# Two layers with a mixture of experts: expert places ranked by token count, ten of sixteen of 64 tokens, two column groups of TensorE at once

### What does this kernel compute?

```python
def _moe(h, router_w, router_b, w_gate, w_up, w_down):
    s = jax.nn.sigmoid(jnp.einsum('btd,de->bte', h, router_w))
    sel = s + router_b
    # groups of 4 experts: the best group by the sum of its two largest, then the two best experts in it
    ...
    gates = jnp.sum(jax.nn.one_hot(top_idx, N_EXPERTS) * top_w[..., None], axis=-2)
    hid = jax.nn.silu(jnp.einsum('btd,edf->btef', h, w_gate)) * jnp.einsum('btd,edf->btef', h, w_up)
    hid = hid * gates[..., None]
    return jnp.einsum('btef,efd->btd', hid, w_down)
```

### Which lines change?

Places are now ranked by token count, and the code of the sixteen places is unrolled.

- Places 0, 1, 3, 6, 9 and 12 are wide (128 rows), the other ten narrow (64 rows). Experts 0 and 1 keep places 0 and 1; the four largest of the others take the other wide places. `x_slots` and `y_slots` shrink to 6 x 128 + 10 x 64 = 1408 rows, and the zero fill to 22 DMAs.
- VectorE ranks the experts: a key of 16 times the count and a tie-break, a comparison of all pairs (16x16), a sum. The rank gives the slot base. The flag now asks whether a wide count is over 128 or a narrow one over 64. `order_experts` inverts the rank into `expert_at`, the expert of each place, ahead of the branch.
- SP reads the expert of a place into a register and loads its units from there. The order within a place becomes gate 0, up 0, gate 1, up 1, down 0, down 1.
- In a narrow place, gate and up alternate record by record: gate's result goes to PSUM partitions 64 to 127 and up's to 0 to 63 of one bank, each from 64 stationary columns. The two halves of down alternate likewise. Its tokens lie as [2 halves x 64 tokens, 512], so four transposes turn them, and ACT copies one bank of x, half as much of the hidden layer and one bank of y.
- Token loads and result stores go as two DMAs each, of 2 KB rows. VectorE's product of a narrow place waits for the transposes of the place before.

```diff
-SMALL = 956 + 16 * 10 + 1024 + 16
-CAP = P
+SMALL = 956 + 16 * 5 + 1024 + 16
+CAP, NARROW = P, P // 2
+WIDE_AT = (0, 1, 3, 6, 9, 12)
+NARROW_AT = tuple(p for p in range(16) if p not in WIDE_AT)
+ORDER = WIDE_AT + NARROW_AT
+RANK_AT = tuple(ORDER.index(p) for p in range(16))
+ROW_AT = tuple(r * NARROW + min(r, len(WIDE_AT)) * (CAP - NARROW) for r in range(17))
+ROWS = ROW_AT[-1]
+BLANKS = ROWS * D // (P * 512)
+
+
+def narrow_banks():
+
+    out = {}
+    for p in NARROW_AT:
+        out[p] = 3 if out.get(p - 1) == 7 else 7
+    return out
+
+
+NARROW_BANK = narrow_banks()
 
 
...
+        x_slots = nc.dram_tensor("x_slots", [ROWS, D], F32)[:, :]
+        y_slots = nc.dram_tensor("y_slots", [ROWS, D], F32)[:, :]
         work = sb("work", [P, WORK])
 
...
-                with sp.Fori(1, E // 2) as r:
-                    for i in range(2 * RING):
-                        sp.wait_ge(free[i], r + (BASE[phase][i] + 1))
-                        sp.dma_start(slots[i], ws[r * (2 * RING) + (UNIT0[phase] + i)]).then_inc(loaded[i], 16)
+                sp.wait_ge(routed, 4 * layer + 4)
+                for p in range(2, E):
+                    so = p % 2 * RING
+                    expert = sp.value_load(expert_at[0:1, RANK_AT[p]:RANK_AT[p] + 1], min_val=0, max_val=E - 1)
+                    for i in (0, 2, 1, 3, 4, 5):
+                        sp.wait_ge(free[so + i], p // 2 + (BASE[phase][so + i] + 1))
+                        sp.dma_start(slots[so + i], ws[expert * RING + (UNIT0[phase] + i)])\
+                            .then_inc(loaded[so + i], 16)
...
+                def project_narrow(p, slot_behind):
+
+                    bk, x = bank[NARROW_BANK[p]], xg_narrow[p % 2]
+                    for k in range(KD):
+                        for kind in range(2):
+                            i = p % 2 * RING + 2 * kind + k // 4
+                            if k % 4 == 0:
+                                pe.wait_ge(loaded[i], p // 2 * 16 + 16 * (BASE[phase][i] + 1))
+                            w = slots[i].rearrange("p (k f) -> p k f", k=4)
+                            out = bk[NARROW:P] if kind == 0 else bk[0:NARROW]
+                            last = mm(out, x[:, k % 4, k // 4, :], w[:, k % 4, :], start=(k == 0), stop=(k == KD - 1))
+                            if k == 0 and kind == 0:
+                                last.then_inc(free[slot_behind], 1)
+                            if k == 3:
+                                last.then_inc(free[i], 1)
+                            if k == KD - 1:
+                                last.then_inc((gate_done, up_done)[kind], 1)
+
+                def turn_hidden(p, slots_behind):
+
+                    n = CAP if p in WIDE_AT else NARROW
+                    pe.wait_ge(hid_done, p + 1 + 48 * layer)
                     for j in range(DE // P):
-                        last = tr(bank[4][:, j * P:(j + 1) * P], hid1[:, j * P:(j + 1) * P], ident)
-                        if j == 0:
-                            last.then_inc(free[nx + 1 if more_gate else so + 3], 1)
+                        last = tr(bank[4][:, j * n:(j + 1) * n], hid1[0:n, j * P:(j + 1) * P], ident[0:n, 0:n])
+                        if j < len(slots_behind):
+                            last.then_inc(free[slots_behind[j]], 1)
                     last.then_inc(htr_done, 1)
-                    if more_x:
-                        pe.wait_ge(x_tok_loaded[n], ep * 16 + (16 + 112 * layer))
-                        for half in range(2):
-                            for j in range(4):
-                                last = tr(bank[half][:, j * P:(j + 1) * P],
-                                          x_tok[n][:, (4 * half + j) * P:(4 * half + j + 1) * P], ident)
-                            last.then_inc(x_turned, 1)
-                    for i in (4, 5):
-                        pe.wait_ge(loaded[so + i], ep * 16 + 16 * (BASE[phase][so + i] + 1))
-                    pe.wait_ge(hidT_done, ep * 2 + (n + 1) + 48 * layer)
-                    pe.wait_ge(p_y_read, ep * 4 + (2 * n + 1) + 33 * layer)
+
...
+                def down_narrow(p):
+
+                    so = p % 2 * RING
+                    for j in range(DE // P):
+                        for half in range(2):
+                            w = slots[so + 4 + j // 2].rearrange("p (k d) -> p k d", k=2)
+                            last = mm(bank[5][half * NARROW:(half + 1) * NARROW], hidT1[:, j * NARROW:(j + 1) * NARROW],
+                                      w[:, j % 2, half * 512:(half + 1) * 512], start=(j == 0), stop=(j == 3))
+                            if half == 1 and j == 1:
+                                last.then_inc(free[so + 4], 1)
+                            if j == 3:
+                                last.then_inc(down_done, 1)
...
+                for p in range(E):
+                    so, nx = p % 2 * RING, (p + 1) % 2 * RING
+                    behind = 1 if p == 0 else nx + 5
+                    if p in WIDE_AT:
+                        project_wide(p, 1, behind)
+                        behind = so + 3
+                    if p + 1 < E:
+                        pe.wait_ge(xg_read, 2 * p + 4 + 32 * layer)
+                        if p + 1 in WIDE_AT:
+                            pe.wait_ge(sg_done, p + 1 + 48 * layer)
+                            project_wide(p + 1, 0, behind)
+                            turn_hidden(p, (nx + 1,))
+                        else:
+                            project_narrow(p + 1, behind)
+                            turn_hidden(p, (nx + 1, nx + 3))
+                    else:
+                        turn_hidden(p, (behind,))
+                    if p + 2 < E:
+                        turn_x(p + 2)
+                    for i in (4, 5):
+                        pe.wait_ge(loaded[so + i], p // 2 * 16 + 16 * (BASE[phase][so + i] + 1))
+                    pe.wait_ge(hidT_done, p + 1 + 48 * layer)
+                    pe.wait_ge(p_y_read, 2 * p + 1 + 33 * layer)
+                    if p in WIDE_AT:
+                        down_wide(p)
+                    else:
+                        down_narrow(p)
...
+                def load_x(p):
+                    n = p % 2
                     for half in range(2):
-                        act.wait_ge(x_turned, count + half + 32 * layer)
-                        A(xg[n][:, 4 * half:4 * half + 4, :].rearrange("p a b -> p (a b)"), bk[half][:], ACT.Copy)\
-                            .then_inc(xg_read, 1)
-
-                def load_x(n, e):
-                    act.dma_start(x_tok[n], x_rows[e]).then_inc(x_tok_loaded[n], 16)
-
-                def silu(count):
-                    act.wait_ge(gate_done, count + 48 * layer)
-                    A(sg1, bank[2][:], ACT.Silu).then_inc(sg_done, 1)
-
-                def expert(ep, n, more_gate=True, more_x=True, more_load=True):
-                    if more_gate:
-                        act.wait_ge(hid_done, ep * 2 + (n + 1) + 48 * layer)
-                        silu(ep * 2 + (n + 2))
-                    act.wait_ge(htr_done, ep * 2 + (n + 1) + 48 * layer)
-                    A(hidT1, bank[4][:], ACT.Copy).then_inc(hidT_done, 1)
-                    if more_x:
-                        take_x(n, bank[0:2], ep * 4 + (2 * n + 5))
-                    if more_load:
-                        load_x(n, ep * 2 + (n + 4))
-                    act.wait_ge(y_tok_stored[n], ep * 16 + (16 + 144 * layer))
+                        src = x_rows[RANK_AT[p]][:, half * 512:(half + 1) * 512]
+                        if p in WIDE_AT:
+                            act.dma_start(x_tok[n][:, half * 512:(half + 1) * 512], src).then_inc(x_tok_loaded[n], 16)
+                        else:
+                            act.dma_start(x_tok[n][half * NARROW:(half + 1) * NARROW, 0:512], src)\
+                                .then_inc(x_tok_loaded[n], 16)
...
+                counts = bank[7][:, 64 + NT * E:64 + (NT + 1) * E]
+                L(STT(ex_key, counts, 16.0, cc("first"), ALU.mult, ALU.add))
+                L(TT(ex_cmp, bcm(ex_key, E), bc3(ex_key, E), ALU.is_gt))
+                L(V.tensor_reduce(ex_rank, ex_cmp, AX.X, ALU.add))
+                L(TS(ex_key, ex_rank, len(WIDE_AT) - 0.5, float(NARROW - CAP), ALU.is_le, ALU.mult))
+                L(TT(ex_key, counts, ex_key, ALU.add))
+                L(V.tensor_reduce(ex_most, ex_key, AX.X, ALU.max))
+                TS(flag[:, 0:1], ex_most, NARROW + 0.5, None, ALU.is_ge).then_inc(routed, 1)
+                L(TS(slot_base, ex_rank, float(CAP - NARROW), float((CAP - NARROW) * len(WIDE_AT)), ALU.mult, ALU.min))
+                L(STT(slot_base, ex_rank, float(NARROW), slot_base, ALU.mult, ALU.add))
+                dve.wait_ge(routed, 4 * layer + 2)
...
+            def order_experts(layer):
+
+                i16 = cc("i16")
+                L = line
+                L(TT(ex_cmp, bcm(ex_rank, E), bc3(ex_ids, E), ALU.is_equal))
+                L(TT(ex_cmp, ex_cmp, bcm(i16, E), ALU.mult))
```

(67 more changed lines are left out.)

132 lines of the change are left out of this document (65 added, 67 removed).

### What did one profiled run look like?

The page is one execution under the profiler, slowest core; times in us unless marked ns, Lnnn a source line. Parts: engine busy times, 40 slices in busy tenths (PEclk is TensorE's granted clock), DMA queues, the critical chain, the costliest instruction groups (busy, mean ns, idle before and its releaser), DMA issues.

```text
span 2170.6 us, 21539 instructions
## 1 busy us (share of the span) xinstructions
PE 1924.3 (89%) x7940; PEld 1217.6 (56%) x7940; DVE 562.0 (26%) x1265; ACT 477.2 (22%) x873; POOL 159.7 (7%) x188
## 2 busy tenths in 40 slices
PE   4899899979989988978999999588888789999994
PEld 2455688755568787546444444346666554444443
DVE  2573443436443342122000000163332220000002
ACT  1244221214441112011111111133331111111111
POOL 0010110100010120001000000104221010000001
PEclk8899778879988568987999999888999889999997
DMA  8122323302221443136788884400302548888732
GB/s 331 54 83 78 117 85 130 117 31 88 78 88 78 191 150 117 39 151 236 285 345 327 329 337 184 185 18 10 126 10 107 213 165 337 339 317 347 299 158 98
DMA packets 63242, 367.71 MB, mean 169 GB/s; under 512 B 7152, under 2 KB 7408, under 8 KB 26160
## 3 DMA queue, kind: packets, MB, share of 16 engines
q1 hardware_dynamic: 49328, 319.30, 37.3%
q10 hardware_dynamic: 10368, 34.61, 4.4%
q0 software_dynamic: 3456, 12.58, 1.6%
HBM read 339.71 MB, written 35.14 MB: 173 GB/s over the span
## 4 chain that ended last, share of the span: by engine, by line
PE 81%; DVE 10%; ACT 4%; issue 3%; DMA 2%; ACTq 0%; POOL 0%; DVEq 0%; SPq 0%; POOLq 0%
PE bank L854 20%; PE bank L889 11%; PE bank L634 9%; PE bank L735 4%; PE bank L794 4%; PE bank L719 4%; PE bank L1010 3%; PE bank L1076 2%; PE bank L743 2%; PE bank L582 2%; PE bank L567 1%; PE bank L1019 1%; PE bank L561 1%; PE bank L843 1%; DMA ring<-ws 1%
## 5 line engine op out<-in xcount | busy, mean ns | idle before, releaser
L634 PE MATMUL bank<-hT,ring 128*128 128x384 f32 x768 | 265.7, 505 | 15.2 <-issue 10.4
L854 PE MATMUL bank<-work 128*128 128x512 f32 x512 | 224.9, 592 | 0.0
L854 PE MATMUL bank<-ring,work 128*128 128x512 f32 x512 | 224.6, 592 | 0.0
L634 PEld LDWEIGHTS bank<-hT,ring 128*128 128x128 f32 x768 | 149.6, 198 | 122.9 <-issue 23.5
L1870 DVE TENSOR_TENSOR work<-bank,work 128x512 f32<-128x512 f32 x32 | 22.1, 692 | 695.7 <-PE bank L854 695.7
L854 PEld LDWEIGHTS bank<-work 128*128 128x128 f32 x512 | 97.4, 190 | 122.4 <-issue 122.4
L854 PEld LDWEIGHTS bank<-ring,work 128*128 128x128 f32 x512 | 97.2, 190 | 121.4 <-issue 121.4
L889 PE MATMUL bank<-work 128*128 128x512 f32 x256 | 115.5, 605 | 2.7 <-ACT work L1286 1.8
L889 PE MATMUL bank<-ring,work 128*128 128x512 f32 x256 | 114.0, 598 | 2.9 <-ACT work L1286 2.0
L1279 ACT ACTIVATE work<-bank 128x512 f32<-128x512 f32 x32 | 19.1, 598 | 403.9 <-PE bank L854 403.9
L1010 PE MATMUL bank<-hT,ring 128*128 128x384 f32 x256 | 92.8, 528 | 15.1 <-ACT work L1388 13.4
(11 more groups left out here) (323 smaller groups left out, 2371.5 us busy)
## 6 DMA issues: line engine op xcount, KB each, us to landing
ring<-ws SPq DMA_DIRECT2D x192, 1024.0 KB, 7.2
work<-ws SPq DMA_DIRECT2D x96, 1024.0 KB, 9.4
y_slots<-work ACTq DMA_DIRECT2D x32, 512.0 KB, 5.5
work<-x_slots ACTq DMA_DIRECT2D x28, 512.0 KB, 3.3
x_slots<-s_gla SPq DMA_DIRECT2D x32, 256.0 KB, 7.5
work<-lruw_in ACTq DMA_DIRECT2D x8, 256.0 KB, 2.8
xT<-x_in SPq DMA_DIRECT2D x1, 1536.0 KB, 8.2
y_out<-hT SPq DMA_DIRECT2D x4, 384.0 KB, 2.9
```

What stands on the lines that cost most here:

```text
L634: last = mm(bank[b % 2][:, 0:T], w[:, b % 2, k, :], hT[:, k, :], start=(k == 0), stop=(k == KD - 1))
L854: last = mm(out[:], xg[n][:, k, :], w[:, k % 4, :], start=(k == 0), stop=(k == KD - 1))
```

### How long did it take before?

| what | value |
|---|---|
| median of 3 runs | 2178.56 us (2172.76 to 2180.43) |
| the profiled execution's own time | 2172.54 us |
| its span, first to last instruction | 2170.6 us |
| busy: PE, VectorE, ACT, POOL | 1924.3, 562.0, 477.2, 159.7 us |
| mean granted clock of TensorE | 0.89 |
| moved by DMA | 367.71 MB, mean 169 GB/s |

### Did it help?

Run time went down by 7.5%.

The changed kernel takes 2016.09 us (median of 4 runs, 2007.37 to 2022.41) against 2175.66 us for the kernel before in the same runs: ratio 0.925, 95% interval 0.921 to 0.929. 165 us were forecast, 160 came. The profiled execution took 2022.41 us, span 2020.4 us.

A forecast was written before the change was run, and what follows sets the result against it. TensorE was taken to bound the expert stages, with DMA next. Stages save 87.2 + 85.6 us, less 7.6 us for the router's tail: 165.2 us, so 2178.56 us becomes 2013 us; range 1990 to 2065.

The forecast's parts named there:

- TensorE's side: Narrow places: two column groups run side by side, saving 10.4 us a place; the stage by TensorE alone is 254.4 us.
- The DMA as the next bound: Expert stages: weight loads at 2.49 us a unit become the bound, so a stage takes 264.4 us.
- upper bound of 9 us for small transfers: Narrow x or y as two DMAs of 2 KB rows: if priced by packet count, 9 us more a layer.
- The tail behind the last load: End of a stage: half a projection, turns and two downs remain after the last weights, 13.4 us from 5.0 us before the last landing.
- The clock: TensorE's new waits in narrow places lower its granted clock: four falls of 1.7 us, 6.8 us a stage.
- Where the waits fall: TensorE's late waits are for loads inside narrow projections, above all on second halves of gate and up.
- The router's tail: VectorE's 14 added operations ahead of the selection matrices cost 3.8 us a layer, bounds 2.9 to 5.3, with nothing hiding them.
- Costed at nothing: SP's register reads, VectorE's new wait, ACT's extra DMA issues, unrolled code and fewer zero fills: no cost or gain counted.
- B: Rival: the DMA rate over a stage stays at 341 GB/s, 310 us a stage, 2092 us in all; chance 0.11.
- A: Rival: the clock falls in all ten narrow places, unhidden: 281.4 us a stage, 2034 us in all; chance 0.17.
- C: Rival: column groups run one after the other, or narrow work gets half clock: slower, 2194 us; chance 0.07.
- D: Rival: some expert's count passes its bound and the dense path runs, 700 us in a layer; chance 0.01.

The follow-up runs named there:

- The order experiment: Changed kernel with units of wide places loaded in the old order (gate 0, gate 1, up 0, up 1, down 0, down 1): 2023.29 us against 2020.91 us.

### Why was the prediction right?

- **TensorE's side.** 10.4 us off a narrow place were forecast; the projections save 6.7 and down 3.5, 10.2. A pair takes 1.02 records' time, against a bound of 2; with one group it takes 2.02 (13.88 us for 16 pairs). Four groups of 32 columns were the right row to go by.
- **The DMA as the next bound.** Right, and it carried the forecast: TensorE alone would have said 254. The last load of place 3 was to land at 58.6 us and lands 59.2 us into layer 1's stage (58.8 in layer 0). From there to the last load 197.4 us were forecast; 205.7 came in layer 1 and 208.3 in layer 0. The term that was mis-sized is the load of a narrow place's tokens. The mean rate is 403 GB/s, but outside these loads it is the 421 of the earlier trace rows:

```profile
1817.00:1828.00 11.00, 9.95 (x40) 3.79 (x37) 0.68 (x1) 1.69 (x3) 0.00 (x0) 1.00 1.01 421
1859.00:1872.00 13.00, 13.00 (x44) 4.83 (x42) 0.69 (x1) 0.60 (x1) 0.00 (x0) 1.00 1.02 418
...
1829.00:1833.00 4.00, 4.00 (x14) 1.47 (x14) 0.00 (x0) 0.87 (x2) 0.00 (x0) 1.00 1.02 330
1881.00:1885.00 4.00, 4.00 (x14) 1.48 (x14) 0.00 (x0) 0.93 (x2) 0.00 (x0) 1.00 1.02 330
```

The last two windows end as the two DMAs of a narrow x land (issued from 1824.6 and from 1876.6, 6.7 to 8.2 us to landing). Seven narrow x lie in the stretch; seven such windows, 30 us together, move 326 to 341 GB/s, 334 on the mean, at a share of 1.02 to 1.05. Against 421 that is 6.2 of the 8.3 us. The window from 1859 holds a wide x and the store of a narrow y, in the same rows of 2 KB, and moves 418. So the 2 KB rows that the prediction feared aren't it, though its upper bound of 9 us for small transfers had the right size. A narrow x writes 64 partitions with each of its DMAs and a wide one 128; that this is the cause is not shown.
- **The tail behind the last load.** 8.4 us forecast; 11.4 came in layer 1 and 9.9 in layer 0. In layer 1 the last down starts 2.34 us late and is partly at the low clock (0.68 on the mean), which costs 1.7 us:

```profile
1959.90 3.65 PE L944 MATMUL bank<-ring,work 128*64 128x512 f32 x16 [0.68 <-ACT work L1409]
...
1966.28 5.35 PE L944 MATMUL bank<-work 128*64 128x512 f32 x16 [2.34 <-ACT work L1409]
```

In the last place ACT copies y and issues its two stores ahead of the last turned hidden layer. ACT's issues were costed at nothing, and here they stand on the path, in the chain of waits:

```profile
1964.31 0.45 ACTq L1389
...
1964.79 0.62 ACTq L1389
```

- **The clock.** 6.8 us a stage were set aside, and this was too much. That falls are partly hidden is right: the stretch takes 205.7 us in layer 1 with no fall (1.00) and 208.3 in layer 0 (0.97). The longest fall of layer 0, beside the same half gate in layer 1:

```profile
1230.37 6.63 PE L881 MATMUL bank<-ring,work 128*128 128x512 f32 x8 [3.29 <-DMA ring<-ws]
...
1903.75 3.70 PE L881 MATMUL bank<-ring,work 128*128 128x512 f32 x8 [3.09 <-DMA ring<-ws]
```

TensorE is 2.9 us late by it and frees its slots late. While loads are queued the DMA doesn't feel it, but from 1262 to 1268 its share is 0.80, as above. In the second profile of the changed kernel the stretch has 0.98 and 0.97 and takes 207.0 and 206.6 us; with the old order of loads in wide places it has 1.00 in both layers and takes 206.0 and 205.3. So falls cost 1 to 3 us in the stretch, and 1.7 in layer 1's tail. This is read from six stages; no run changes the clock alone.
- **The sum.** For layer 1, 264.4 + 0.6 (place 3's load) + 8.3 + 3.0 is 276.3, as measured; for layer 0, 264.4 + 0.2 + 10.9 + 1.5 is 277.0. The 6.8 us for the clock stood in for two terms that were too small, so that 271.2 came within 6 us is in part luck.
- **Where the waits fall.** Forecast in the second halves of narrow projections; 8.1 of 11.4 us were in wide ones, by the order of loads. The order experiment shows that this moved 1.2 us a stage at most.
- **The router's tail.** 3.8 us a layer forecast, 3.9 and 3.7 measured. VectorE's timeline in layer 1 has a 256-element step and the wait ahead of the selection:

```profile
1674.50 0.43 DVE L1922 TENSOR_TENSOR work<-work 128x256 f32<-128x256 f32 x1
...
1681.56 1.27 DVE L1975 TENSOR_SCALAR work<-work 128x128 f32<-128x128 f32 x6 [0.72 <-DVE flag L1954]
```

0.43 where 0.40 was taken, and nothing hid it.
- **Costed at nothing.** Unrolled code, SP's reads and two DMAs for one wide tile cost nothing in a stage that TensorE bounds: with all places wide it is 357.7 us. Under the change, ACT's issues cost about a microsecond at the end, as told.
- **Rivals.** B's mechanism is there by a quarter: the mean rate is under that of the bursts, 403 rather than 341, but only while narrow x land. A came in small part, 1 to 3 us a stage of its 17. C and D did not come.

### What carries over to other kernels?

When an engine's work is halved, work out what the next engine needs from the first moment at which it can run freely; here that gave a stage as 264 us, 12 short of what came, where the halved work alone is 22 short. Price each kind of small transfer by what the rate does while it runs, not by its bytes: a narrow x was worth 0.62 us by bytes and cost some 0.9 more. Once the DMA is full, bytes, the order of loads against the order of use, and the work behind the last load move the end; what TensorE does moves it by little.

### What did the runs show of the hardware that I had not expected?

The DMA engines held 403 GB/s at a share of 1.01 over 205.7 us: 418 to 421 in windows without the tokens of a narrow place, and 326 to 341 in seven of 4 to 5 us with them, at the same share. Two groups of 64 columns with 128x512 moving tiles in f32 keep 98% of full speed each (0.439 us a pair against 0.429), beside DMA at that rate. And a fall of the granted clock that made TensorE 2.9 us late was hidden while the DMA had loads queued; I read the DMA share of 0.80 some 25 us later as its price.
